# A permuted slot table for the expert gather: where in the 64 rows of an expert its tokens lie

## The chip, the cores and the metric

The kernel runs on one core of a Trainium2 chip, and the metric is its device time in microseconds (us), the median of several runs. The engines that matter here are TensorE (PE, matmuls), VectorE (DVE), ScalarE (ACT), GpSimd (POOL, which also issues the indirect transfers, on DMA queue q0) and SyncE (SP, which issues the weight loads, on queue q1). All queues are served by the core's 16 DMA engines.

## The reference

One step of a streaming encoder layer for 512 prompt tokens and 128 sample tokens, 640 rows of 1024 numbers in f32. The attention part (a differential attention and a gated linear attention beside each other) is not touched by the change. The second half is a mixture of experts:

```python
g_idx = top_k(h @ w_group + b_group, 1)                  # one of 4 groups
top_v, top_i = top_k(e_logits of that group, 2)          # two of its 8 experts
expert_id = g_idx * 8 + top_i                            # 32 experts
...
for e in range(N_EXPERTS):
    ye = (jax.nn.silu(hf @ w_gate[e]) * (hf @ w_up[e])) @ w_down[e]
    y = y + combine[:, e:e + 1] * ye
```

w_gate and w_up are 1024 x 256 for each expert, w_down is 256 x 1024, so an expert's weights are 3 MB and all of them 100.7 MB. Each token goes to two experts: 1280 (token, expert) rows in all. Worked out from the reference's routing on its own inputs, the experts 0 to 31 get 44 46 | 38 45 | 39 39 | 33 42 | 37 37 | 43 36 | 44 39 | 38 48 | 37 41 | 39 42 | 40 41 | 47 27 | 35 48 | 30 32 | 48 54 | 29 42 tokens; the bars part the 16 pairs in which the kernel works.

## The kernel before

The attention part fills the first 385 us or so, with the router at its end. Then comes the expert stage: the 32 experts go in 16 pairs. Each expert of a pair has CAP = 64 slots, and the pair's 128 slots are the 128 partitions of one tile: slots 0 to 63 are the even expert's, 64 to 127 the odd one's. No expert has more than 54 tokens here, so the loop for overflow (behind `ovf`) does not run.

A token's rank in its expert (0, 1, 2, ... in token order, by a matmul with a triangular matrix) is turned into a slot in `place` (L1574): `qk` is the expert's parity times 64 plus the rank, and a one-hot matrix `OH` compares it with `iota128`, a table that holds 0 to 127 along the free axis in every partition:

```python
dve.tensor_tensor(OH[:, k * NT + t0:k * NT + t1, :],
                  iota128[:, :].unsqueeze(1).broadcast_to([P, n, P]),
                  bc(qk[:, k, ts], [P, n, P]), ALU.is_equal)
```

Column m of the table is partition m of the tile. `tables` on PE (L2163) multiplies `OH` with the token numbers, and out come two tables with one column for a pair: `idx` (which token's row is fetched into partition m) and `dst` (where that row's result is written). A slot without a token gets an index out of range, and the transfer skips it (`oob_is_err=False`).

For each pair p of the stage:

- POOL gathers up to 128 rows of 4096 bytes from `hn_dram` into `xs` (L731), and later scatters the results `ysb` to `ye_dram` (L719). In its program gather p + 4 stands ahead of scatter p; both wait for PE's work on earlier pairs.
- SP loads `egu` (2 MB, L523) and `edn` (1 MB, L526) of each expert into six buffers. It waits for `gu_done` and `dn_done`, which PE raises when a buffer has been read, so the loads run up to three pairs ahead of PE.
- PE does gate and up (`gate_up`, L2236), then down of the pair before (`down_proj`, L2256), then the transposes of the next pair's tokens (`xs_tr`, L2225) and of the hidden values (L2244). From pair 5 to pair 14 it also does 20 matmuls on the identity matrix that nobody reads (`warm`, L2207).

At the end `ye_dram` is read back (`yg`), weighted and added on DVE, and stored.

The table is made once, in POOL's first 11 us, among other constants (L601 to L648). POOL's `consts` semaphore at the end of these is awaited by ACT (L770), DVE (L1152) and PE (L1779).

Of the kernel before, what the change touches and what calls it, by code (L numbers as in the profile page):

```python
# [43 lines left out]
CAP = 64  # L44
# [28 lines left out]
def build(nc, x, cache_kt, cache_v, state, w_main, w_ga, w_a2b, w_out, cols, k_gain, lam, w_r, b_r,  # L73
          w_gu, w_dn, y_out, k_out, v_out, sp_out, ss_out, hn_dram, ye_dram):
    ctx = ExitStack()
    with ctx:
        def sb(name, shape, dt=F32):
            return ctx.enter_context(nc.sbuf_tensor(name, shape, dt))
# [4 lines left out]
        def at(name, place, words, dt=F32):  # L83

            assert place + words <= ARENA, name
            if place:
                with nc.sbuf_tensor(f"{name}_pad", [P, place], F32), nc.sbuf_tensor(name, [P, words], dt) as t:
                    return t
            with nc.sbuf_tensor(name, [P, words], dt) as t:
                return t  # L90
# [50 lines left out]
        iota_i = at("iota_i", N0 + 3584, P, I32)  # L141
# [97 lines left out]
        iota128 = sb("iota128", [P, P])  # L239
# [353 lines left out]
        def _(pool):  # L593
            n = [0]

            def step(ins):
                n[0] += 1
                ins.then_inc(pool_step, 1)
                pool.wait_ge(pool_step, n[0])
# [4 lines left out]
                               base=0, pattern=[[-1, P]], channel_multiplier=1).then_inc(id_ready, 1)  # L604
# [11 lines left out]
                                    base=0, pattern=[[1, P]], channel_multiplier=-1))  # L616
# [3 lines left out]
                                    base=0, pattern=[[-Q, NB], [0, Q]], channel_multiplier=1))  # L620
            step(pool.memset(tri64[0:CHUNK, CHUNK:P], 0.0))
            step(pool.affine_select(out=strict[:, :], in_=strict[:, :], compare_op=ALU.is_gt, fill=0.0,
                                    base=0, pattern=[[1, P]], channel_multiplier=-1))
            step(pool.affine_select(out=bmask[:, :], in_=bmask[:, :], compare_op=ALU.is_ge, fill=0.0,
                                    base=0, pattern=[[-Q, NB]], channel_multiplier=1))
            step(pool.affine_select(out=bmask[:, :], in_=bmask[:, :], compare_op=ALU.is_ge, fill=0.0,
                                    base=Q - 1, pattern=[[Q, NB]], channel_multiplier=-1))
            for m, c in ((0, C0), (1, C1)):
                cv = c[:, :].rearrange("p (h q) -> p h q", h=H)
                step(pool.affine_select(out=cv, in_=cv, compare_op=ALU.not_equal, fill=1.0,  # L630
                                        base=-Q * m, pattern=[[-2 * Q, H], [-1, Q]], channel_multiplier=1))
# [8 lines left out]
            pool.memset(cur[:, :], 0.0)  # L640
            step(pool.tensor_copy(tok[:, :], tok_i[:, :]))
            step(pool.tensor_scalar(thr[:, :], iota128[:, 1:ROUNDS], float(CAP), None, ALU.mult))
            for k in range(2):
                pool.tensor_scalar(tk[:, 0, k, :], tok[:, :], 1.0, None, ALU.add)
                step(pool.tensor_scalar(tk[:, 1, k, :], tok[:, :], 2.0, float(k + 1), ALU.mult, ALU.add))
# [1713 lines left out]
```

## Time and profile before

| | |
|---|---|
| time, median of 3 runs | 668.17 us (668.04, 668.17, 670.61) |
| span of the profiled execution, taken as its time | 668.4 us |
| PE busy | 601.0 us, 90% |
| DVE, ACT, POOL busy | 38%, 29%, 13% |
| DMA moved | 166.52 MB, mean 249 GB/s |
| expert stage | about 393 us to 646 us |

A share of the whole span says little: the attention part and the expert stage have different limits. In the lines of slices that the profile prints, one digit or one number stands for a fortieth of the span, 16.7 us.

### The profile page before, as it was taken

Reading aid. Unit: us, or ns where it says so; the run is one execution under the profiler, and the core shown is the slowest. Engines: PE = TensorE matmul, PEld = TensorE weight load, DVE = VectorE, ACT = ScalarE, POOL = GpSimd, SP = SyncE. Lnnn points to the kernel's source line nnn. Section 1 sums busy time; section 2 is a strip of 40 time slices with the busy share of each in tenths; the row PEclk is TensorE's granted clock in tenths of the full one; section 3 lists DMA queues with packets and bytes.
Section 4 is the critical chain, followed back from the end, with each engine's and each line's share of the span. In section 5 each row is a group of like instructions: output and inputs, shape, how many; then the busy total and the mean of one; then the engine's idle time right before and its main releaser. Section 6 shows DMA issues by size and latency. Waiting matters only on the chain.

```text
span 668.4 us, 9410 instructions
## 1 busy us (share of the span) xinstructions
PE 601.0 (90%) x3859; PEld 419.1 (63%) x3859; DVE 251.0 (38%) x536; ACT 191.9 (29%) x439; POOL 88.7 (13%) x125
## 2 busy tenths in 40 slices
PE   4999999999989899978999889999999999999920
PEld 4868787777878676665788773444555555555500
DVE  4733355737548356645334951111111111111106
ACT  4340724322334624547443310111111111111110
POOL 5000000011574200001000120121111111110010
PEclk9999999999999889999899899999999999999975
DMA  8120131111226490038599659999999999999448
GB/s 303 49 94 23 61 141 49 43 64 64 94 91 232 150 425 24 1 137 344 219 414 398 232 172 359 419 424 425 428 422 425 423 427 425 426 423 423 176 159 357
DMA packets 24348, 166.52 MB, mean 249 GB/s; under 512 B 4752, under 2 KB 5328, under 8 KB 11120
## 3 DMA queue, kind: packets, MB, share of 16 engines
q1 hardware_dynamic: 17264, 146.36, 54.4%
q0 software_dynamic: 6320, 16.92, 6.5%
q10 hardware_dynamic: 720, 2.62, 1.0%
q8 instruction: 32, 0.52, 0.3%
q14 instruction: 12, 0.10, 0.1%
HBM read 154.74 MB, written 17.43 MB: 258 GB/s over the span
## 4 chain that ended last, share of the span: by engine, by line
PE 70%; DMA 11%; DVE 7%; ACT 5%; issue 3%; POOL 2%; SPq 2%; POOLq 0%; ACTq 0%; DVEq 0%
PE twin L2236 14%; PE twin L1734 7%; PE twin L1736 7%; PE twin L1735 7%; PE twin L2256 7%; DMA edn<-in_w_dn 6%; PE twin L2207 5%; PE twin L1993 3%; PE twin L1994 3%; PE twin L1995 3%; DMA yg<-ye_dram 2%; PE twin L2225 2%; DMA X<-in_x 1%; PE twin L2074 1%; DVE xsT L1669 1%
## 5 line engine op out<-in xcount | busy, mean ns | idle before, releaser
L2236 PE MATMUL twin<-egu,xsT 128*64 128x512 f32 x512 | 113.4, 595 | 7.1 <-DVE xsT L1669 5.2
L1734 PE MATMUL twin<-wH,hH 128*128 128x512 f32 x240 | 97.4, 406 | 0.0
L1736 PE MATMUL twin<-wH,hL 128*128 128x512 f32 x240 | 94.0, 392 | 0.0
L1735 PE MATMUL twin<-wL,hH 128*128 128x512 f32 x240 | 93.9, 391 | 0.0
L2236 PEld LDWEIGHTS twin<-egu,xsT 128*64 128x64 f32 x512 | 40.6, 137 | 68.8 <-issue 68.2
L1675 DVE TENSOR_TENSOR hs<-sil,twin 128x256 f32<-128x256 f32 x16 | 6.7, 421 | 161.1 <-ACT sil L1062 161.1
L2256 PE MATMUL twin<-edn,hTs 128*64 128x512 f32 x256 | 58.1, 593 | 1.8 <-ACT hTs L1066 1.1
L2207 PE MATMUL twin<-ident 128*128 128x128 f32 x484 | 58.2, 281 | 0.0
L2207 PEld LDWEIGHTS twin<-ident 128*128 128x128 f32 x484 | 56.9, 197 | 0.0
L1062 ACT ACTIVATE sil<-twin 128x256 f32<-128x256 f32 x16 | 6.1, 384 | 163.3 <-PE twin L2236 163.3
L1734 PEld LDWEIGHTS twin<-wH,hH 128*128 128x128 f32 x240 | 45.4, 189 | 10.7 <-issue 1.8
L1736 PEld LDWEIGHTS twin<-wH,hL 128*128 128x128 f32 x240 | 45.2, 188 | 9.8
L1735 PEld LDWEIGHTS twin<-wL,hH 128*128 128x128 f32 x240 | 45.4, 189 | 8.4
L2256 PEld LDWEIGHTS twin<-edn,hTs 128*64 128x64 f32 x256 | 20.4, 137 | 36.5 <-issue 35.2
L1129 DVE SCALAR_TENSOR_TENSOR wL<-win,colt,wH 128x512 fp32r<-128x512 f32 x48 | 40.3, 900 | 5.4 <-ACT wH L761 5.4
L1669 DVE TENSOR_TENSOR xsT<-twin,colt 128x512 f32<-128x512 f32 x32 | 20.6, 686 | 50.1 <-PE twin L2225 50.1
L731 POOL DMA_INDIRECT xs<-hn_dram,idx x16 | 16.1, 1007 | 173.5 <-ACT ysb L1077 152.3
L761 ACT ACTIVATE wH<-win,colt 128x512 fp32r<-128x512 f32 x48 | 30.7, 717 | 8.5 <-DMA win<-in_w_main 8.5
L1077 ACT ACTIVATE ysb<-twin 128x512 f32<-128x512 f32 x32 | 17.4, 595 | 50.8 <-PE twin L2256 50.8
L898 ACT ACTIVATE E<-twin,nm 128x128 f32<-128x128 f32 (+3 forms) x32 | 16.6, 524 | 30.9 <-DVE nm L1354 30.9
L656 POOL TENSOR_TENSOR zV<-zK 128x512 f32<-128x512 f32 x5 | 5.3, 1053 | 145.3 <-ACT zK L785 145.3
L719 POOL DMA_INDIRECT ye_dram<-ysb,dst x16 | 16.1, 1005 | 53.0 <-ACT ysb L1077 49.4
(318 smaller groups left out, 841.4 us busy)
## 6 DMA issues: line engine op xcount, KB each, us to landing
egu<-in_w_gu SPq DMA_DIRECT2D x32, 2048.0 KB, 35.2
edn<-in_w_dn SPq DMA_DIRECT2D x32, 1024.0 KB, 38.7
win<-in_w_main SPq DMA_DIRECT2D x12, 1024.0 KB, 5.1
Kc<-in_cache_kt SPq DMA_DIRECT2D x8, 1024.0 KB, 8.1
Vc<-in_cache_v SPq DMA_DIRECT2D x8, 1024.0 KB, 7.8
X<-in_x SPq DMA_DIRECT2D x10, 512.0 KB, 8.1
yg<-ye_dram SPq DMA_DIRECT2D x5, 1024.0 KB, 8.9
woin<-in_w_out SPq DMA_DIRECT2D x3, 1024.0 KB, 5.1
```

Source lines behind the costliest of these rows:

```text
L761: act.activation(wH[k][:, o], win[k][:, o], ACT.Copy, scale=g1[:, 4 * k + s:4 * k + s + 1]).then_inc(wH_ready, 1)
L1129: dve.scalar_tensor_tensor(out=wL[k][:, o], in0=win[k][:, o], scalar=g1[:, 4 * k + s:4 * k + s + 1], in1=wH[k][:, o].bitcast(F32), op0=ALU ...
L1669: dve.tensor_tensor(xsT[q][:, 4 * hf:4 * hf + 4, :], bank[hf][:, :].rearrange("p (c s) -> p c s", c=4), bc(g2[:, 4 * hf:4 * hf + 4], [P, 4 ...
L1734: pe.matmul(bank[i][:, :], hH[:, d, i, :], wH[k][:, cs], start=(d == 0), stop=False)
L1735: pe.matmul(bank[i][:, :], hH[:, d, i, :], wL[k][:, cs], start=False, stop=False)
L1736: ins = pe.matmul(bank[i][:, :], hL[:, d, i, :], wH[k][:, cs], start=False, stop=(d == DC - 1))
L1993: pe.matmul(out, xH[i % 2][:, c, :], w_high, start=(c == 0), stop=False)
L1994: pe.matmul(out, xH[i % 2][:, c, :], w_low, start=False, stop=False)
L1995: ins = pe.matmul(out, xL[i % 2][:, c, :], w_high, start=False, stop=(c == H - 1))
L2207: pe.matmul(bank[b][:, 0:P], ident[:, :], ident[:, :], start=True, stop=True)
L2236: ins = pe.matmul(bank[2 + q][CAP * j:CAP * j + CAP, :], xsT[q][:, c, j * CAP:(j + 1) * CAP], egu[places[j]][:, c, :], start=(c == 0), sto ...
L2256: ins = pe.matmul(bank[4 + 2 * q + hf][CAP * j:CAP * j + CAP, :], hTs[q][:, f, j * CAP:(j + 1) * CAP], edn[places[j]][:, f, hf * 512:(hf + ...
```

## The change

Two instructions are added to POOL's constants, after `thr` has been read from the plain table. The table is written again, in another order: column m = 64 a + 8 b + c now holds 64 a + b + 8 c (a is 0 or 1, b and c run from 0 to 7). A token of rank r in its expert therefore lies in partition 64 a + 8 (r mod 8) + (r div 8): ranks 0, 1, 2, ... lie in rows 0, 8, 16, ..., 56, then 1, 9, 17, and so on. Before, the tokens filled rows 0, 1, 2, ... and the empty slots were the last ones.

```diff
@@ -640,6 +640,8 @@
             pool.memset(cur[:, :], 0.0)
             step(pool.tensor_copy(tok[:, :], tok_i[:, :]))
             step(pool.tensor_scalar(thr[:, :], iota128[:, 1:ROUNDS], float(CAP), None, ALU.mult))
+            step(pool.iota(iota_i[:, :], pattern=[[CAP, 2], [1, 8], [8, CAP // 8]], base=0, channel_multiplier=0))
+            step(pool.tensor_copy(iota128[:, :], iota_i[:, :]))
             for k in range(2):
                 pool.tensor_scalar(tk[:, 0, k, :], tok[:, :], 1.0, None, ALU.add)
                 step(pool.tensor_scalar(tk[:, 1, k, :], tok[:, :], 2.0, float(k + 1), ALU.mult, ALU.add))
```

On POOL, in the constants at the program's start, these rows stood before (`iota` in a row is the table `iota128`):

```order
L641 CAST tok<-tok_i 128x5
L642 TENSOR_SCALAR thr<-iota 128x9
L644 TENSOR_SCALAR tk<-tok 128x5
L645 TENSOR_SCALAR tk<-tok 128x5
L644 TENSOR_SCALAR tk<-tok 128x5
```

and these stand there now:

```order
L641 CAST tok<-tok_i 128x5
L642 TENSOR_SCALAR thr<-iota 128x9
L643 IOTA iota_i 128x128
L644 CAST iota<-iota_i 128x128
L646 TENSOR_SCALAR tk<-tok 128x5
L647 TENSOR_SCALAR tk<-tok 128x5
```

Nothing else moves on any engine: the line numbers behind grow by two, and every other instruction and transfer is the same in shape and order. What differs is the content of `idx` and `dst`: which partitions of a gather and of a scatter carry a row, and which are skipped.

## Rows read from the trace of the kernel before

**Rows 1.** The page, busy slices: GB/s of each fortieth of the span.

```profile
GB/s 303 49 94 23 61 141 49 43 64 64 94 91 232 150 425 24 1 137 344 219 414 398 232 172 359 419 424 425 428 422 425 423 427 425 426 423 423 176 159 357
```

**Rows 2.** Busy time by window in the expert stage: start:end, length, engines, clock, DMA, GB/s.

```profile
core 0: us, PE busy (x) PEld busy (x) DVE busy (x) ACT busy (x) POOL busy (x), PEclk, DMA share, GB/s
520.00:560.00 40.00, 38.84 (x246) 24.09 (x246) 4.00 (x7) 4.04 (x9) 6.03 (x6) 1.00 1.01 426
```

**Rows 3.** The chain that ended last, one pair's period: start, duration, what.

```profile
475.90 7.02 PE twin L2236 x32
...
487.59 4.47 PE twin L2207 x40
492.06 7.02 PE twin L2236 x32
```

**Rows 4.** PE's timeline, gate/up and down: start, duration, in brackets idle time before.

```profile
524.35 7.09 PE L2236 MATMUL twin<-egu,xsT 128*64 128x512 f32 x32
...
541.01 7.09 PE L2236 MATMUL twin<-egu,xsT 128*64 128x512 f32 x32 [0.43 <-issue]
...
608.67 7.09 PE L2236 MATMUL twin<-egu,xsT 128*64 128x512 f32 x32 [0.28 <-issue]
...
624.83 7.09 PE L2236 MATMUL twin<-egu,xsT 128*64 128x512 f32 x32
...
636.82 3.65 PE L2256 MATMUL twin<-edn,hTs 128*64 128x512 f32 x16 [1.09 <-ACT hTs L1066]
```

**Rows 5.** DMA queues, and issues with median us to landing.

```profile
q8 instruction: 32, 0.52, 0.3%
...
xs<-hn_dram,idx POOLq DMA_INDIRECT x16, 10.6
ye_dram<-ysb,dst POOLq DMA_INDIRECT x16, 14.5
```

**Rows 6.** Busy time by window, the end of the weight stream (columns as in rows 2).

```profile
620.00:622.00 2.00, 2.00 (x20) 2.00 (x19) 1.11 (x2) 0.70 (x2) 0.91 (x1) 1.00 0.79 332
...
630.00:632.00 2.00, 2.00 (x12) 0.72 (x10) 0.00 (x0) 0.03 (x1) 0.00 (x0) 1.00 0.18 74
632.00:634.00 2.00, 2.00 (x12) 0.68 (x10) 0.42 (x1) 0.35 (x1) 0.00 (x0) 1.00 0.16 66
634.00:636.00 2.00, 1.72 (x10) 0.39 (x6) 0.00 (x0) 0.60 (x2) 0.00 (x0) 1.00 0.01 4
```

**Rows 7.** Busy time by window, the last scatter, with no other transfer beside it.

```profile
644.00:644.20 0.20, 0.00 (x0) 0.00 (x0) 0.00 (x0) 0.00 (x0) 0.00 (x0) 0.50 0.94 369
...
644.40:644.60 0.20, 0.00 (x0) 0.00 (x0) 0.00 (x0) 0.00 (x0) 0.00 (x0) 0.50 0.81 308
644.60:644.80 0.20, 0.00 (x0) 0.00 (x0) 0.00 (x0) 0.00 (x0) 0.00 (x0) 0.50 0.39 124
644.80:645.00 0.20, 0.00 (x0) 0.00 (x0) 0.00 (x0) 0.00 (x0) 0.00 (x0) 0.50 0.21 82
645.00:645.20 0.20, 0.00 (x0) 0.00 (x0) 0.00 (x0) 0.00 (x0) 0.00 (x0) 0.50 0.11 41
```

**Rows 8.** POOL's timeline, the last gather, and two scatters behind it.

```profile
587.73 1.00 POOL L731 DMA_INDIRECT xs<-hn_dram,idx  x1 [14.88 <-ACT ysb L1077]
589.03 1.01 POOL L719 DMA_INDIRECT ye_dram<-ysb,dst  x1 [0.31 <-issue]
604.60 0.99 POOL L719 DMA_INDIRECT ye_dram<-ysb,dst  x1 [14.56 <-ACT ysb L1077]
```

**Rows 9.** POOL's timeline, the constants.

```profile
6.14 0.24 POOL L635 IOTA iota_i<- 128x128 int32 x1
...
6.75 0.29 POOL L638 CAST iota<-iota_i 128x128 f32<-128x128 int32 x1
...
10.06 0.53 POOL L647 MEMSET qz<- 128x512 f32 x1
```

**Rows 10.** ACT's timeline, its first instruction behind the wait for POOL's constants.

```profile
25.20 0.30 ACT L771 ACTIVATE strictR<-strict 128x128 fp32r<-128x128 f32 x1
```

## The prediction

> **What bounds the kernel now.** The change alters nothing but which rows of the 16 gathers and 16 scatters are filled, so I read the expert stage alone. First the slices: from 417.8 to 618.3 us the DMA engines move 414 to 428 GB/s in twelve slices running, then 176 [rows 1]; a window inside gives 426 GB/s at a clock of 1.00, with PE busy 38.84 of 40 us [rows 2]. PE and DMA are both full there, so the question is which one sets the pace. PE's own work for a pair is 492.06 - 475.90 = 16.16 us, 4.47 of it the 20 idle matmuls [rows 3]. A little later the starts of gate and up come slower: from 524.35 to 608.67 us are five pairs, 16.86 us each, with idle gaps ahead of them; the last pair takes 624.83 - 608.67 = 16.16 us again [rows 4]. So PE sets the pace before and behind, and over those five pairs it waits 84.32 - 5 x 16.16 = 3.5 us in all. What it waits for must be the weights, since nothing else of a pair is new.
>
> **How late the weights are, and on which engine.** One DMA engine moves 426 / 16 = 26.6 GB/s, so a row of 4096 bytes takes it 0.154 us, and its share of a pair's 6 MB (393,216 bytes) takes 14.8 us. With 16 rows of gather and scatter on top a pair costs it 17.3 us, more than PE's 16.16; with 8 rows 16.0, less. A load has landed when its last engine is through, so the pace of the stage is that of the engine with the most rows. This is why the map from partitions to engines decides the sign of the change, and the trace has to give it.
>
> The last scatter, pair 15 with 29 and 42 tokens, runs alone. The share of the 16 engines is 0.94 and 0.81 in the windows up to 644.60 us, then 0.39, 0.21 and 0.11 [rows 7]. I try three maps. (A) Engine = partition div 8: the rows would lie on ten engines, eight of them with 8 rows; the share could never pass 0.63 and would stay at 0.5 to the end. (B) Engine = partition mod 16: nobody has more than 5 rows, all are through in 0.8 us, while the transfer goes on from about 643.8 to 645.2. (C) Four partitions in turn on each of 8 engines, and again from partition 32: engines 0 to 7 serve the even expert's slots 0 to 31 four apiece and then slots 32 to 63, engines 8 to 15 the odd one's. Then 15 engines have at least 4 rows (one has 1), three go on (8, 8, 6) and two finish: 0.6 us near full, then 3/16 = 0.19, then 2/16 = 0.13. This is what the rows show.
>
> The Trainium skill's page "DMA: Bandwidth & Descriptors", section "The descriptor swizzle", writes map C for a plain transfer of 128 partitions; its table "Specifications" gives 8 partitions for an engine as a convention, which read as blocks of 8 would be map A. By the first the time hardly moves, by the second it falls to about 664.1 us (a rival below); the trace agrees with the first.
>
> A second view bears on it. At the end of the stream the share falls step by step: 0.79 at 620 us, 0.18 and 0.16 from 630 to 634, 0.01 after, which is 0.3 us of one engine, so the last is through at about 634.3 [rows 6]. Counting map C with the experts' tokens, rows of all gathers and of scatters 0 to 13 per engine are: engine 8 224, engine 0 220, engine 9 206, engine 1 188, engine 10 170, engine 2 154, engine 11 146, engine 3 130, the others 112 to 124. Such a spread gives a stair. Under map A eight engines would end within 1.5 us of each other, and the share would stand near 0.5 up to 634.
>
> **The change, part by part.** *The two instructions.* The nearest rows are the first filling of the same table: 0.24 and 0.29 us, and from the start of the one to the end of the other, with two small ones between, 0.9 us [rows 9]. Bounds: nothing, or 0.9 us on POOL. The constants then end at 10.6 + 0.9 = 11.5 us at the latest. ACT's first use of them is at 25.20 us [rows 10], 13.7 us later. I take 0; without this cover it would be 0.9.
>
> *The permutation.* Of ranks 0 to 31 each lies in a partition whose number mod 8 is 0 to 3, and by map C those are the even engines' partitions alone. So engines 0, 2, 4, 6 carry 8 rows each for an even expert of 32 or more tokens, 8, 10, 12, 14 for an odd one; the odd engines share what goes beyond 32. Counted as above: even engines 236 to 240, odd ones 42 to 79. The total is the same; the most loaded engine goes from 224 to 240.
>
> What of it reaches PE: the last wait is at 608.67. By then all 16 gathers were issued and scatters up to pair 11 (589.03), while scatter 12 comes at 604.60, behind the loads in question [rows 8]. Rows up to there on the worst engine: before, engine 8 with 120 + 92 = 212 (engine 0 116 + 93 = 209); after, engine 0 with 128 + 96 = 224. Both start equal: the first pairs give the worst engine 8 rows either way, and from 417.8 us on it is never idle [rows 1]. So 12 rows x 0.154 = 1.85 us of wait are added, spread over pairs 10 to 14. The extra rows come from the experts with few tokens (27, 30, 32, 33, 35), in which the old worst engines had only 4 to 7 rows and the new ones have 7 or 8.
>
> *Behind it.* The stream ends 16 rows = 2.5 us later, about 636.8 instead of 634.3; down of the last pair began at 636.82 [rows 4] and now comes 1.85 later, at 638.7, so no wait takes its place. The first gather and the last scatter have an engine with 8 rows in both kernels: 0. Gathers land in 10.6 and scatters in 14.5 us [rows 5], and the last pair's gather is issued at 587.73 for a gate and up at 624.83 [rows 4, 8], with at most 8 rows on an engine as before: 0. What PE and DVE do with the tile does not depend on which rows are filled: 0.
>
> Sum: 668.4 + 1.85 = 670.3 against the profiled execution. It lies 0.2 above the median of the runs, so the forecast is 668.2 + 1.85 = **670.0**.
>
> **The rivals.** A measurement of this kernel tells about 0.5% (3.3 us) from no change.
>
> *No change (668.2).* If PE's 3.5 us came from loads that SP issues late, not from the worst engine, then its rows would not matter. For it: loads wait for PE's buffers. Against it: the DMA engines are full all that time, and the gaps begin only after some 120 us of growing lag.
>
> *Faster (664.1).* If blocks of 8 partitions went to an engine after all, its most rows would go from 240 to 165. That is 75 x 0.154 = 11.6 us less DMA, of which PE's own 16.16 us per pair lets through only the 3.5 us of waits, and about 0.6 more from shorter first and last transfers: 668.2 - 4.1. Against it stand both views above. The page named before also says, in "Latency and other measured facts", that engines 7 and 15 are usually slower; both get fewer rows after, so by that rule the time would fall too, by those 3.5 us at most. The trace does not bear it out: the stair fits the row counts.
>
> *Slower (about 680).* Queue q8, which carries instructions, has 32 packets at 0.3% of 16 engines' span [rows 5]: 0.003 x 16 x 668.4 / 32 = 1.0 us each. Some ten fall into the stream. If one engine serves them all, it carries 10 us, or 65 rows, more. The stair shows a third late engine: 0.16 x 16 = 2.6 engines at 632 to 634 us, where the counts leave two. Engines 2 (154 + 65) and 11 (146 + 65) fit. Is it engine 11, then after the change it has 71 + 65 rows and is harmless. Is it engine 2, then it has some 304 against 224 before, 80 x 0.154 = 12 us more, and the time is 680. The window holds 0.16 x 16 x 2 = 5.1 us of engines; engine 8 takes 2.0 of it and engine 0, four rows earlier, 1.7; the third has 1.4 left and ends about 1 us ahead of the last. Engine 11 would end (224 - 211) x 0.154 = 2 us ahead, engine 2 (219) 0.8, and the rounding of the 0.3% lets either fit; if the ten packets are spread over several engines, the price is a fraction of it. What decides is whether they sit on one engine and that one is even; I leave 0.07.
>
> **How the numbers follow.** Forecast, 1 to 3 us slower: 0.70. No change: 0.13. Faster: 0.05. Slower by the instruction queue: 0.07. Slower otherwise (eight late engines instead of two, each able to hold up a load): 0.05. The last two and a little of the forecast's upper end make slower 0.13; faster by over 0.5% 0.04; the rest, 0.83, is within. The range goes from no change with the runs' own scatter, 667.9, to the bound at which all 16 rows, the 0.9 us of constants and two rows (0.3, my choice) for eight late engines count, 668.2 + 2.5 + 0.9 + 0.3 = 671.9.
>
> **What would show it.** Right: at the end of the stream the share of the DMA engines drops to about 0.5 around 612 us and stays there till some 636, then falls at once; starts of gate and up from pair 10 to 14 come evenly, near 17.2 us; the last scatter never passes 0.65. Wrong: a share that stays near 1 and drops at once (map A), or one engine alone (0.06) for some 10 us at the end, with periods above 17.5 (instructions on an even engine).

## The result and the profile after

The median of six runs is 674.32 us (672.57 to 676.5), against 670.55 us (668.04 to 671.91) for the kernel before in six runs of the same session, the three of the forecast among them. The ratio is 1.0065 with a 95% interval of 1.0039 to 1.0092: by the ratio slower by 4.4 us (2.6 to 6.2), and by the medians 3.8. The forecast was 670.0 with a range to 671.9. The sign and the mechanism are there; the size is not. Three profiles of heavy tables (this one, the change once more, and its mirror image in runs 6 and 2 below) show the same growth of the expert stage, so it is no accident of one execution.

The profiled execution of after took 672.57 us, its span is 670.6 us. PE's timeline of after, gate and up of some pairs and the last down (columns as in rows 4):

```profile
397.45 7.09 PE L2238 MATMUL twin<-egu,xsT 128*64 128x512 f32 x32 [1.11 <-DVE xsT L1671]
...
473.24 7.09 PE L2238 MATMUL twin<-egu,xsT 128*64 128x512 f32 x32
490.09 7.09 PE L2238 MATMUL twin<-egu,xsT 128*64 128x512 f32 x32 [0.61 <-issue]
...
610.16 7.09 PE L2238 MATMUL twin<-egu,xsT 128*64 128x512 f32 x32
626.32 7.09 PE L2238 MATMUL twin<-egu,xsT 128*64 128x512 f32 x32
638.30 3.65 PE L2258 MATMUL twin<-edn,hTs 128*64 128x512 f32 x16 [1.09 <-ACT hTs L1068]
```

From 473.24 to 610.16 us are eight pairs, 17.1 us each, 136.92 - 8 x 16.16 = 7.6 us of waiting. Before it was five pairs and 3.5 us [rows 4]. The last pair takes 16.16 us again, and the last down has the same 1.09 us ahead of it as before. What PE waits for in that stretch, in PE's waits from 400 to 645 us (total, times, longest):

```profile
PE twin L2238 <- issue: 2.8, 7, 0.6
PE twin L2258 <- DMA edn<-in_w_dn: 2.6, 7, 0.5
```

It is the loads of the weights: `edn` by name, and gate and up's wait for `egu` appears as "issue". The two add up to 5.4 of the 7.6 us; the rest has no row in this view. The end of the weight stream, by window (columns as in rows 2):

```profile
608.00:612.00 4.00, 3.86 (x29) 2.67 (x29) 0.00 (x0) 0.00 (x0) 0.00 (x0) 1.00 0.94 388
612.00:616.00 4.00, 4.00 (x22) 1.63 (x20) 0.00 (x0) 0.00 (x0) 0.00 (x0) 1.00 0.58 238
616.00:620.00 4.00, 4.00 (x20) 1.55 (x18) 0.42 (x1) 0.38 (x1) 0.00 (x0) 1.00 0.50 213
...
632.00:634.00 2.00, 2.00 (x12) 0.67 (x10) 0.13 (x1) 0.38 (x1) 0.00 (x0) 1.00 0.48 205
634.00:636.00 2.00, 2.00 (x12) 0.72 (x10) 0.29 (x1) 0.00 (x0) 0.00 (x0) 1.00 0.31 131
636.00:638.00 2.00, 1.21 (x6) 0.20 (x2) 0.00 (x0) 1.12 (x3) 0.00 (x0) 1.00 0.03 12
```

Eight of the 16 engines run out of work around 612 us and eight go on to 634: a share of 0.50 where before it fell in steps to 0.16 [rows 6]. The last scatter of after, by window:

```profile
645.40:645.60 0.20, 0.00 (x0) 0.00 (x0) 0.00 (x0) 0.00 (x0) 0.00 (x0) 0.50 0.78 287
...
646.20:646.40 0.20, 0.00 (x0) 0.00 (x0) 0.00 (x0) 0.00 (x0) 0.00 (x0) 0.50 0.50 205
...
646.60:646.80 0.20, 0.00 (x0) 0.00 (x0) 0.00 (x0) 0.00 (x0) 0.00 (x0) 0.50 0.11 41
```

It ends on eight engines where before it ended on two or three [rows 7].

**A measure that is steadier than the time.** The stage begins at another time in each profile, 395.7 to 400.4 us, although the attention part ahead of it is the same in all, and from the last pair's gate and up to the end there are 43.5 to 44.3 us in each. So below I compare the stage itself: from the first gate and up to the last. Before's last is in rows 4; its first is this one:

```profile
400.04 7.09 PE L2236 MATMUL twin<-egu,xsT 128*64 128x512 f32 x32 [1.11 <-DVE xsT L1669]
```

Before: 624.83 - 400.04 = 224.8 us. After: 626.32 - 397.45 = 228.9 us, 4.1 more. The stream, from the same start to the landing of the last `edn` load, is 634.97 - 400.04 = 234.9 us before and 637.01 - 397.45 = 239.6 after: 4.6 more, where 16 rows of 0.154 us would be 2.5.

### The profile page after: what moved, and what is told of

Its sections match the earlier page's. It is cut to its first block, busy times and chain, and to the rows that moved or that the text cites. A ratio compares the mean times of both kernels' runs of the same rounds, so it can differ in the third digit from the quotient of the medians.

```text
span 670.6 us, 9412 instructions
## 1 busy us (share of the span) xinstructions
PE 598.5 (89%) x3859; PEld 417.3 (62%) x3859; DVE 250.9 (37%) x536; ACT 191.7 (29%) x439; POOL 89.4 (13%) x127
## 4 chain that ended last, share of the span: by engine, by line
PE 62%; DMA 18%; DVE 7%; ACT 5%; issue 3%; POOL 2%; SPq 2%; POOLq 0%; ACTq 0%; DVEq 0%
DMA edn<-in_w_dn 13%; PE twin L2238 11%; PE twin L1736 7%; PE twin L1738 7%; PE twin L1737 7%; PE twin L2258 6%; PE twin L2209 3%; PE twin L1995 3%; PE twin L1997 3%; PE twin L1996 3%; DMA yg<-ye_dram 2%; DMA X<-in_x 1%; DVE xsT L1671 1%; POOL zK L665 1%; PE twin L2227 1%
## 6 DMA issues: line engine op xcount, KB each, us to landing
egu<-in_w_gu SPq DMA_DIRECT2D x32, 2048.0 KB, 38.1
```

## The experiments

The theory: the most loaded DMA engine sets the pace, by map C of the prediction, and besides its rows it costs that eight engines are equally late. The rivals: the added instructions or the rewritten table cost by themselves; single engines are slow for another reason (the instruction queue), so that it matters which engine is loaded; rows alone make the loss. Each kernel keeps the second writing of the table and changes only what is written; runs 4, 5 and 7 need two or four `iota` passes for it instead of one, in POOL's constants, which end at 11.9 us in run 5, with ACT's first use of them at 25.3. The diffs are against the kernel after, cut to the lines that write the table or change; where `+` lines stand alone they replace after's one `iota`, and `...` or a missing tail stands for `channel_multiplier=0`. Runs 1 to 4 were timed beside 32 runs of the kernel before on one chip (median 670.37 us), runs 5 to 8 beside 23 on another (668.51 us). The ratios are those on record; the quotient of two medians differs from them by up to 0.002.

| run | most rows on an engine | engines with that many | time, us | ratio (95%) | stage, us |
|---|---|---|---|---|---|
| before | 224 | 1 (second 220) | | | 224.8 |
| after | 240 | 8 (236 to 240) | 674.32 | 1.0065 (1.0039 to 1.0092) | 228.9 |
| 1 old order | 224 | 1 (second 220) | 669.7 | 0.9985 (0.9961 to 1.0009) | 226.0 |
| 2 odd engines | 240 | 8 | 675.13 | 1.0065 (1.0039 to 1.0092) | 228.7 |
| 3 spread | 165 | others from 129 up | 664.66 | 0.9922 (0.9893 to 0.995) | 221.2 |
| 4 turned by two | 224 | 1 (second 220) | 671.78 | 1.0028 (1.0004 to 1.0052) | 226.3 |
| 5 two late | 240 | 2 | 670.79 | 1.0016 (0.9991 to 1.004) | 226.4 |
| 6 change again | 240 | 8 | 676.44 | 1.0106 (1.0069 to 1.0142) | 228.7 |
| 7 seven each | 210 | 8 | 668.86 | 1.0000 (0.9976 to 1.0024) | 225.0 |
| 8 spread, 17 idle matmuls | 165 | others from 129 up | 661.59 | 0.9897 (0.986 to 0.9934) | 217.6 |

**Run 1, the old order written again.** Both instructions stay, the content is that of before.

```diff
-pool.iota(iota_i[:, :], pattern=[[CAP, 2], [1, 8], [8, CAP // 8]], base=0, ...)
+pool.iota(iota_i[:, :], pattern=[[1, P]], base=0, ...)
```

> The two added instructions alone: the table is written a second time, in the old order. All theories: the rows of every engine are as before, so the ratio to before is 1.000; if the instructions themselves cost what their rows bound, at most 0.9 us, 1.0013. A ratio of 1.004 or more would mean that the loss does not come from the permutation at all.

The ratio is 0.9985, and the interval holds 1: the instructions cost nothing that can be measured, and the loss is the order's. PE's timeline of run 1, first and last gate and up:

```profile
396.87 7.09 PE L2238 MATMUL twin<-egu,xsT 128*64 128x512 f32 x32 [1.10 <-DVE xsT L1671]
...
622.88 7.09 PE L2238 MATMUL twin<-egu,xsT 128*64 128x512 f32 x32
```

226.0 us, 1.2 more than before with the same rows in the same partitions. So a single profile carries an uncertainty of this size, and the one on which the forecast was built is the lowest of the three with these row counts (before, runs 1 and 4; mean 225.7).

**Run 2, the odd engines.** The first 32 ranks go to the odd engines instead: they have 236 to 240 rows, the even ones 42 to 79 (the 37 of the expectation below is a miscount).

```diff
-pattern=[[CAP, 2], [1, 8], [8, CAP // 8]], base=0
+pattern=[[CAP, 2], [1, 8], [-32, 2], [8, 4]], base=32
```

> The mirror image of the change: the filled rows go to partitions whose number mod 8 is 4 to 7, so the odd engines carry 236 to 240 rows and the even ones 37 to 79. Row counts alone (the forecast): as the change should have been, 1.003. One even engine also serves the instruction queue and is heavy in the change: here it is light, so again 1.003, clearly below the 1.0065 of the change, and the last loads land some 2 us earlier than with the change. Eight late engines instead of two are what costs: eight are late here too, so 1.0065. The instruction queue sits on an odd engine: 1.0065 or more.

1.0065 again. PE's timeline of run 2, first and last gate and up:

```profile
400.39 7.09 PE L2238 MATMUL twin<-egu,xsT 128*64 128x512 f32 x32 [1.11 <-DVE xsT L1671]
...
629.09 7.09 PE L2238 MATMUL twin<-egu,xsT 128*64 128x512 f32 x32
```

The stage is 228.7 us. It does not matter which eight engines are loaded. An instruction queue that loads one fixed engine, the prediction's rival of 680 us, would have to show in this run or in after; neither shows one engine alone for some 10 us at the end. The windows of run 2 at the end of the stream:

```profile
636.00:636.50 0.50, 0.50 (x6) 0.21 (x4) 0.00 (x0) 0.28 (x1) 0.00 (x0) 1.00 0.54 229
636.50:637.00 0.50, 0.50 (x6) 0.21 (x4) 0.36 (x1) 0.10 (x1) 0.00 (x0) 1.00 0.35 147
...
638.50:639.00 0.50, 0.50 (x4) 0.14 (x2) 0.00 (x0) 0.00 (x0) 0.00 (x0) 1.00 0.08 33
```

Eight engines whose rows differ by at most 4, which is 0.6 us, end over some 2.4 us.

**Run 3, ranks dealt round the engines.** Rank r goes to engine r mod 8 of its half, so each engine has 129 to 165 rows.

```diff
-pattern=[[CAP, 2], [1, 8], [8, CAP // 8]], base=0
+pattern=[[32, 4], [1, 8], [8, 4]], base=0
```

> Ranks go round the eight engines of a half, rank r to engine r mod 8: all 16 engines carry 129 to 165 rows. Row counts alone: no engine costs more than 16.4 us a pair, PE sets the pace at 16.16 us, the 3.5 us of waits and some 0.6 us of first and last transfers go: 0.994. One engine that also serves the instruction queue (65 rows' worth more) has 195 to 230 and stays near the 224 of before: 0.997 to 1.000, with waits left in front of gate and up.

0.9922, faster than before by 5.2 us of 670.37 (3.4 to 7.2). PE's timeline of run 3, first and last gate and up, and then all of PE's waits from 400 to 645 us:

```profile
397.49 7.09 PE L2238 MATMUL twin<-egu,xsT 128*64 128x512 f32 x32 [1.11 <-DVE xsT L1671]
...
618.71 7.09 PE L2238 MATMUL twin<-egu,xsT 128*64 128x512 f32 x32
```

```profile
PE twin L2238 <- DVE xsT L1671: 4.1, 5, 0.8
PE twin L2258 <- ACT hTs L1068: 1.1, 1, 1.1
```

No wait for a load is left. The same bytes are moved: only their distribution over the engines is another. Under map A this order would still put 8 rows on each of four engines for every expert of 32 tokens or more. That is the plainest evidence for map C and for the step that the most loaded engine sets the pace.

**Run 4, the old spread turned by two engines.** The partitions of before, but the engines with the most rows are now 10 and 2 instead of 8 and 0.

```diff
+iv = iota_i[:, :].rearrange("p (g e j) -> p g e j", g=4, e=8)
+step(pool.iota(iv[:, :, 2:8, :], pattern=[[32, 4], [4, 6], [1, 4]], base=0, ...))
+step(pool.iota(iv[:, :, 0:2, :], pattern=[[32, 4], [4, 2], [1, 4]], base=24, ...))
```

> The old order of ranks, but each group of four partitions is moved on by two engines: engines 2 and 10 get 220 and 224 rows instead of 0 and 8, all other numbers of before move along. Row counts alone: 1.000. If the instruction queue sits on engine 2 or 10, that engine has 224 + 65: slower by up to 10 us less what the end of the stream has to spare, 1.010 to 1.015. If it sits on another engine: 1.000, or below if it sat near the late ones before.

1.0028, whose interval begins just above 1. PE's timeline of run 4, first and last gate and up:

```profile
395.68 7.09 PE L2240 MATMUL twin<-egu,xsT 128*64 128x512 f32 x32 [1.11 <-DVE xsT L1673]
...
621.95 7.09 PE L2240 MATMUL twin<-egu,xsT 128*64 128x512 f32 x32
```

The stage is 226.3 us, beside 226.0 in run 1. Ten packets of 1 us on engine 2 on top of its 220 rows would have made some 10 us. Whether the 1.9 us are a real difference between engines these runs do not tell.

**Run 5, two late engines.** The same maximum as after, 240 rows (224 by the last wait), but on engines 0 and 8 alone; no other has more than 206.

```diff
+iv = iota_i[:, :].rearrange("p (a s) -> p a s", a=2)
+for lo, hi, first in ((0, 4, 0), (32, 36, 4), (4, 32, 8), (36, 64, 36)):
+    step(pool.iota(iv[:, :, lo:hi], pattern=[[CAP, 2], [1, hi - lo]], base=first, ...))
```

> Only engines 0 and 8 are filled first, for every expert, the others as before: these two carry 240 rows each as the worst engines of the change do, nobody else more than 206. Row counts alone: the same 12 rows more than before by the last wait, 1.85 us, 1.003, and the same as the change. If the rest of the change's loss comes from eight late engines instead of two (a load waits for the latest of eight, each delayed by chance), it is missing here: 1.003, with the change at 1.005 to 1.007.

1.0016 (0.9991 to 1.004), so +1.1 us (-0.6 to 2.7). PE's timeline of run 5, first and last gate and up, and between them the first and last of those that wait:

```profile
400.25 7.09 PE L2240 MATMUL twin<-egu,xsT 128*64 128x512 f32 x32 [1.11 <-DVE xsT L1673]
...
541.61 7.09 PE L2240 MATMUL twin<-egu,xsT 128*64 128x512 f32 x32 [0.69 <-issue]
...
610.46 7.09 PE L2240 MATMUL twin<-egu,xsT 128*64 128x512 f32 x32 [0.37 <-issue]
626.62 7.09 PE L2240 MATMUL twin<-egu,xsT 128*64 128x512 f32 x32
```

226.4 us: 0.7 more than the mean of before, run 1 and run 4. The windows of run 5 show two engines at the end, 2/16 = 0.13:

```profile
630.00:632.00 2.00, 2.00 (x12) 0.72 (x10) 0.00 (x0) 0.00 (x0) 0.00 (x0) 1.00 0.19 80
...
634.00:636.00 2.00, 2.00 (x12) 0.69 (x10) 0.42 (x1) 0.14 (x1) 0.00 (x0) 1.00 0.13 53
```

**Run 6, the change again**, on the same chip as run 5.

> The changed kernel once more, on the same chip as the other three: row counts alone 1.003; with the extra of eight late engines 1.005 to 1.007.

1.0106 (1.0069 to 1.0142). PE's timeline of run 6, first and last gate and up, and between them the same pairs as in run 5:

```profile
400.07 7.09 PE L2238 MATMUL twin<-egu,xsT 128*64 128x512 f32 x32 [1.10 <-DVE xsT L1671]
...
543.45 7.09 PE L2238 MATMUL twin<-egu,xsT 128*64 128x512 f32 x32 [0.74 <-issue]
...
612.15 7.09 PE L2238 MATMUL twin<-egu,xsT 128*64 128x512 f32 x32 [0.22 <-issue]
...
628.78 7.09 PE L2238 MATMUL twin<-egu,xsT 128*64 128x512 f32 x32 [0.23 <-issue]
```

228.7 us, 2.3 more than run 5 at the same maximum; the two ratios' intervals do not meet. Between the two medians lie 676.44 - 670.79 = 5.7 us; the stage shows 2.3 of them, and what makes up the rest the profiles don't tell. What differs is how many engines have the maximum, and with it what the others carry, which is less than the maximum in both.

**Run 7, eight late engines with fewer rows.** One rank in eight is taken from the even engines: each has 7 rows of a full transfer, 210 in all (196 by the last wait), 14 fewer than before's worst.

```diff
+iv = iota_i[:, :].rearrange("p (a b c) -> p a b c", a=2, b=8)
+step(pool.iota(iv[:, :, :, 0:3], pattern=[[CAP, 2], [1, 8], [8, 3]], base=0, ...))
+step(pool.iota(iv[:, :, 0:4, 3], pattern=[[CAP, 2], [1, 4]], base=24, ...))
+step(pool.iota(iv[:, :, :, 4:8], pattern=[[CAP, 2], [1, 8], [8, 4]], base=28, ...))
+step(pool.iota(iv[:, :, 4:8, 3], pattern=[[CAP, 2], [1, 4]], base=60, ...))
```

> Eight late engines as in the change, but with 7 rows in each transfer instead of 8: 210 rows each, 14 fewer than the two worst engines of before. Row counts alone: by the last wait 196 rows instead of 212, 2.5 us of the 3.5 us of waits go: 0.996. With 1 to 1.5 us extra for eight late engines: 0.998. If eight late engines cost by themselves and rows don't matter: 1.0065 as the change.

1.0000 (0.9976 to 1.0024). PE's timeline of run 7, first and last gate and up:

```profile
398.95 7.09 PE L2242 MATMUL twin<-egu,xsT 128*64 128x512 f32 x32 [1.11 <-DVE xsT L1675]
...
623.97 7.09 PE L2242 MATMUL twin<-egu,xsT 128*64 128x512 f32 x32 [0.23 <-issue]
```

The stage is 225.0 us, 0.7 below the mean of the three with 224 rows. By rows alone it had to be faster: 212 - 196 = 16 rows by the last wait, 16 x 0.154 = 2.5 us, a ratio of 0.996, which the interval leaves out. So here too the eight cost most of what the rows gave. Against run 6, which has eight late engines as well, run 7 has 224 - 196 = 28 rows fewer, 4.3 us by the count, and its stage is 3.7 us shorter: with the number of late engines held, the rows count nearly as the prediction said. The windows of run 7:

```profile
630.00:632.00 2.00, 2.00 (x12) 0.86 (x10) 0.42 (x1) 0.38 (x1) 0.00 (x0) 1.00 0.45 188
632.00:634.00 2.00, 2.00 (x12) 0.69 (x8) 0.00 (x0) 0.00 (x0) 0.00 (x0) 1.00 0.15 61
634.00:636.00 2.00, 0.92 (x8) 0.26 (x5) 0.00 (x0) 1.36 (x3) 0.00 (x0) 1.00 0.01 4
```

The eight do not end together: the share falls from 0.45 over 0.15 to nothing within some 3 us.

**Run 8, the spread with fewer idle matmuls.** Run 3's table, and 17 idle matmuls for a pair instead of 20, since PE no longer waits.

```diff
+pattern=[[32, 4], [1, 8], [8, 4]], base=0
-warm(20, 2 + (p + 1) % 2)
+warm(17, 2 + (p + 1) % 2)
```

> The even spread of the third run, and 17 idle matmuls a pair instead of 20. PE then needs 16.16 - 0.67 = 15.49 us a pair, 6.7 us less over ten pairs; the DMA engines need 14.8 us and 10 rows, 16.35 us a pair, so they set the pace again once the lead that is left in the spread (loads land after some 38 us instead of 42) is used up, some 3.5 us. Pace theory: 3 to 4 us faster than the spread, 0.986 to 0.988. If PE's clock falls for want of idle matmuls: 0.992 or slower.

0.9897 (0.986 to 0.9934), the fastest of all: 6.9 us below the kernel before. Its stage is 3.6 us shorter than run 3's, as forecast (3 to 4 us); the ratio misses the 0.986 to 0.988 expected, which its interval still reaches. The granted clock is 1.00 in every window from 400 to 630 us, so the idle matmuls that were left out cost no clock. PE's timeline of run 8, first and last gate and up, and between them the place where waits come back:

```profile
397.59 7.09 PE L2238 MATMUL twin<-egu,xsT 128*64 128x512 f32 x32 [1.11 <-DVE xsT L1671]
...
550.27 7.09 PE L2238 MATMUL twin<-egu,xsT 128*64 128x512 f32 x32
...
583.22 7.09 PE L2238 MATMUL twin<-egu,xsT 128*64 128x512 f32 x32 [0.96 <-issue]
599.56 7.09 PE L2238 MATMUL twin<-egu,xsT 128*64 128x512 f32 x32 [0.78 <-issue]
615.20 7.09 PE L2238 MATMUL twin<-egu,xsT 128*64 128x512 f32 x32
```

583.22 to 599.56 is 16.34 us: the stream sets the pace again, at 165 rows.

## Why the prediction came out as it did

**Right.** The pace of the stage is that of the most loaded engine, by map C: 0.50 from 616 to 634 us in after, and run 3 without one wait for a load. The Trainium skill, page "DMA: Bandwidth & Descriptors", section "The descriptor swizzle", writes this map for a plain transfer of 128 partitions. The shares of 0.50 and run 3 agree with it for indirect ones. The two instructions cost nothing that run 1 could show. The periods are even at 17.1 us, forecast near 17.2. No wait takes the place at the last down, and the first gather costs nothing more. The last scatter, put at 0, takes 3.6 us from issue to landing in after and in run 6, against 3.2 before.

**The step that failed: "two rows (0.3, my choice) for eight late engines".** It stood in the upper bound alone, and as a rival with a chance of 0.05; the sum itself had nothing for it.
**The term for the rows.** 12 rows, 1.85 us, were put at PE. Run 5, which adds just these, gives 1.1 us (-0.6 to 2.7) in time and 0.7 in the stage. This agrees with the term and is not resolved from nothing; that rows do count is shown by run 7 against run 6, and by run 3.

**The base.** The prediction took the span, 668.4 us, for the profiled execution's time. In the later runs the time is 1.9 to 2.1 us above the span (672.57 and 670.6 in after), so that execution took about 670.4 and was most likely the longest of the three runs, 670.61; that it lies 0.2 above their median does not hold then. Their median of 668.17 was low as well: with six runs it is 670.55. Of the miss, 674.32 - 670.0 = 4.3 us, 2.4 are this base and 1.9 the size of the change (3.8 between the medians, 1.85 forecast). (The twelve full slices of rows 1 read 419 to 428 GB/s, not 414 to 428; nothing hangs on it.)

**Three forecasts of detail.** The share of the last scatter was to stay under 0.65 and begins at 0.78: the odd engines carry ten of the 42 rows there, and the forecast left them out. The waits were to come in pairs 10 to 14; they come three pairs sooner. With eight late engines the lag uses up the loads' lead earlier. And the share at the end of the stream was to fall at once from 0.5; it falls from 634 us on, by way of 0.31 to 0.03, over some 2.5 us, which is the failed step seen from another side.

**The rivals.** No change, and faster by blocks of 8 partitions, are out by the interval and by the windows. The instruction queue on one fixed engine is out by runs 2 and 4. The odd engines loaded (run 2) and nearly empty (after) give the same ratio, 1.0065, so no odd engine is slower by itself to a degree that shows. The same page of the Trainium skill, section "Latency and other measured facts", has engines 7 and 15 usually slower. These runs don't bear it out. What was called slower otherwise is what happened.

## What to carry to other kernels

Where PE and DMA are both full, count the rows of every indirect transfer by DMA engine, with a map read off a lone transfer whose share falls in steps, and order the indices so that the engines come out even: the same bytes took 0.9922 of the time when dealt round and 1.0065 when heaped on eight engines. The number of engines at the maximum has a price of its own, here some 2.3 us for eight instead of two, since a load lands with its slowest engine. And take a base, or a wait of a few microseconds, from several executions, and look how the span stands to the time before making a sum against it.

## What the runs showed of the hardware

The distribution alone moved the time over 1.4%, at the same bytes and with all engines busy: run 3 shows a DMA share of 1.01 and 423 GB/s in the window that rows 2 give with 1.01 and 426. A full share thus tells nothing of whether anyone waits; here is run 3's window, in which PE is busy for all of it:

```profile
520.00:560.00 40.00, 40.00 (x241) 21.59 (x241) 3.42 (x6) 3.71 (x8) 4.26 (x5) 1.00 1.01 423
```

And loads with the same rows around them do not land alike: in before and run 1, which fill the same partitions, the medians of the `edn` loads issued between 450 and 462 us are 1.8 us apart (36.3 and 38.1 us from issue to landing), and the waits begin a pair earlier in run 1. This scatter, too, is left without a cause.
